# A gating unit's layer norm rows applied by VectorE instead of GpSimd, and weight loads issued at another place

**Profile.** How to read it: one execution, slowest core, us unless ns; L and a number is a source line. 1 busy time by engine, 2 the same in 40 slices (tenths; PEclk the granted TensorE clock), 3 DMA queues, 4 the chain that set the end, 5 groups by cost and what they waited for, 6 DMA issues and landing times.

```text
span 1755.6 us, 27147 instructions; the slowest of 8 cores (1743.3 to 1755.6 us)
## 1 busy us (share of the span) xinstructions
PE 1605.8 (91%) x8310; PEld 767.6 (44%) x8310; DVE 1202.0 (68%) x3536; ACT 642.8 (37%) x827; POOL 332.8 (19%) x491
## 2 busy tenths in 40 slices
PE   2788877989998999879999999999999999999995
PEld 0333433444444655544444444444444444444442
DVE  7836675665666646646547988767777777777877
ACT  2576255445444133666245440034101430044212
POOL 1000003566600004490820000000000000000100
PEclk9899998999999999999999999999999999999998
DMA  8853333445466273437581445544555455445735
GB/s 145 154 96 73 62 61 74 105 88 117 90 130 112 55 138 84 106 53 136 154 143 36 85 85 86 95 85 84 90 89 87 85 86 95 84 85 91 132 66 192
DMA packets 47548, 171.88 MB, mean 98 GB/s; under 512 B 6128, under 2 KB 7600, under 8 KB 42160
## 3 DMA queue, kind: packets, MB, share of 16 engines
q0 software_dynamic: 28912, 125.75, 42.5%
q1 hardware_dynamic: 18496, 44.39, 8.7%
HBM read 278.25 MB, written 17.60 MB: 169 GB/s over the span
## 4 chain that ended last, share of the span: by engine, by line
PE 73%; DVE 9%; ACT 6%; issue 4%; POOL 3%; DMA 3%; SPq 0%; DVEq 0%; ACTq 0%; POOLq 0%
PE PA L1001 21%; PE PB L1001 20%; PE PA L702 14%; PE PA L897 4%; ACT arena L1108 3%; PE PA L708 3%; PE PA L738 3%; DVE arena L1475 2%; DVE arena L1345 1%; PE PA L871 1%; DMA arena<-slabs 1%; POOL arena L528 1%; PE PB L897 1%; POOL arena L530 1%; DMA arena<-w_hist 1%
## 5 line engine op out<-in xcount | busy, mean ns | idle before, releaser
L702 PE MATMUL PA<-arena 128*128 128x512 bf16 x1728 | 398.0, 388 | 8.6 <-ACT arena L1122 8.6
L1001 PE MATMUL PA<-arena 128*128 128x512 bf16 x1792 | 395.0, 379 | 3.8 <-DMA arena<-slabs 2.2
L1001 PE MATMUL PB<-arena 128*128 128x512 bf16 x1664 | 366.2, 380 | 0.7 <-DVE arena L1826 0.7
L1001 PEld LDWEIGHTS PA<-arena 128*128 128x128 bf16 x1792 | 175.3, 98 | 216.5 <-issue 7.2
L1510 DVE SCALAR_TENSOR_TENSOR arena<-PB,arena 128x128 bf16<-128x128 f32 x896 | 193.8, 286 | 100.8 <-PE PB L631 100.8
L702 PEld LDWEIGHTS PA<-arena 128*128 128x128 bf16 x1728 | 168.9, 100 | 208.5 <-issue 27.9
L1001 PEld LDWEIGHTS PB<-arena 128*128 128x128 bf16 x1664 | 163.0, 98 | 198.4 <-issue 3.4
L1856 DVE TENSOR_TENSOR arena<-arena,PA 128x512 f32<-128x512 f32 x184 | 119.0, 682 | 35.3 <-PE PA L1001 28.4
L1475 DVE TENSOR_TENSOR arena<-arena 128x2048 bf16<-128x2048 bf16 (+1 forms) x108 | 81.9, 758 | 83.4 <-ACT arena L1108 74.3
L1108 ACT ACTIVATE arena<-arena 128x4096 bf16<-128x4096 bf16 x32 | 115.4, 3608 | 36.7 <-DMA arena<-xp 36.7
L738 PE MATMUL PA<-arena 128*128 128x512 bf16 x512 | 118.0, 384 | 4.1 <-DVE arena L1532 4.1
(11 more groups left out here) (249 smaller groups left out, 1974.3 us busy)
## 6 DMA issues: line engine op xcount, KB each, us to landing
arena<-slabs POOLq DMA_DIRECT2D x146, 512.0 KB, 6.2
arena<-xp POOLq DMA_DIRECT2D x32, 1024.0 KB, 9.5
arena<-w_uv POOLq DMA_DIRECT2D x4, 2048.0 KB, 17.7
arena<-xT SPq DMA_DIRECT2D x16, 512.0 KB, 13.2
yT<-arena SPq DMA_DIRECT2D x32, 256.0 KB, 2.4
tab<-arena SPq DMA_DIRECT2D x8, 768.0 KB, 7.4
arena<-tab SPq DMA_DIRECT2D x8, 768.0 KB, 5.7
arena<-w_hist POOLq DMA_DIRECT2D x4, 1024.0 KB, 25.6
```

Source lines behind the costliest of these rows:

```text
L702: i = e.matmul(bank[2 * (k % 2) + h], lhsT=xr[n % 4][:, 2048 * cc + 128 * kk:2048 * cc + 128 * kk + 128], rhs=Wssm[:, kk, 512 * h:512 * h ...
L1001: o = e.matmul(bank_of(u, m), lhsT=w_[:, i, :], rhs=X[:, i, :], start=(first and i == 0), stop=(i == 7), skip_group_check=not first)
```

**Old kernel.**

| | us |
|---|---|
| device time, median of 3 runs | 1759.57 (1758.7 to 1763.71) |
| device time of the profiled execution | 1757.16 |
| its span on the slowest core (core 7) | 1755.6 |
| PE busy | 1605.8 (91%) |
| DVE (VectorE) busy | 1202.0 (68%) |
| ACT (ScalarE) busy | 642.8 (37%) |
| POOL (GpSimd) busy | 332.8 (19%) |
| 740 to 760 us: PE, DVE, ACT, POOL busy | 17.86, 9.95, 13.01, 13.51 |
| 760 to 780 us | 16.27, 11.36, 10.00, 19.57 |
| 780 to 790 us | 6.79, 1.75, 6.95, 9.71 |
| 800 to 820 us | 20.00, 12.90, 11.60, 0.00 |

**Reference program.**

```python
def layernorm(x, g, b):
    xf = x.astype(jnp.float32)
    mu = jnp.mean(xf, axis=-1, keepdims=True)
    var = jnp.mean(jnp.square(xf - mu), axis=-1, keepdims=True)
    y = (xf - mu) * lax.rsqrt(var + EPS) * g.astype(jnp.float32) + b.astype(jnp.float32)
    return y.astype(x.dtype)

def s5_mixer(u, a_re, a_im, b_re, b_im, c_re, c_im, d, log_dt, glu_w, glu_b):
    ...
    y = jax.nn.gelu(y.reshape(bsz, seq, SSM_WIDTH))
    gate = jax.nn.sigmoid(y @ glu_w.astype(jnp.float32) + glu_b.astype(jnp.float32))
    return (y * gate).astype(dtype)

def sgu_mixer(z, ln_g, ln_b, w_s, b_s):
    bsz, seq, _ = z.shape
    u, v = jnp.split(jax.nn.gelu(z), 2, axis=-1)
    v = layernorm(v, ln_g, ln_b)
    v = v.reshape(bsz, seq // SGU_CHUNK, SGU_CHUNK, SGU_HEADS, SGU_HEAD_DIM)
    causal = jnp.tril(jnp.ones((SGU_CHUNK, SGU_CHUNK), dtype=bool))
    w = jnp.where(causal[None], w_s, jnp.zeros_like(w_s))
    mixed = jnp.einsum('hts,bcshd->bcthd', w, v) + b_s.T[:, :, None]
    return u * mixed.reshape(bsz, seq, SGU_WIDTH)

def reference(x, ...):
    h = rmsnorm(x, norm_mix_g[l]); z = h @ w_in[l]
    y_ssm, y_sgu = s5_mixer(z[..., :SSM_WIDTH], ...), sgu_mixer(z[..., SSM_WIDTH:], ...)
    x = x + concatenate([rmsnorm(y_ssm), rmsnorm(y_sgu)]) @ w_out[l]
    x = x + jnp.square(jax.nn.relu(rmsnorm(x) @ w_up[l])) @ w_down[l]
    return rmsnorm(x, norm_final_g)
```

**Change tried.** The factor and offset rows are applied by VectorE in its loop over groups: block 0 at group 28, block 1 at 29, blocks 2 and 3 at 30, blocks 4 to 7 at 31. GpSimd no longer does them; it issues the gate weights' loads as soon as 24 input groups are done. The first L881 waits for four blocks, the second for all eight. The mask product on `wmT` moves from group 26 to group 29.

```diff
--- before.py
+++ after.py
@@ -522,16 +522,9 @@
             e.dma_start(out=lnrows[:, 1, :], in_=rows_d[1:2, :].partition_broadcast(128).rearrange("p o f -> p (o f)")).then_inc(s_ln, 16)
             e.dma_start(out=A(44, 1024), in_=sguw_d[:, :]).then_inc(s_wm, 16)
             e.dma_start(out=smask, in_=smask_d[:, :]).then_inc(s_wm, 16)
-            e.wait_ge(s_ln, 32)
-            for c in range(8):
-                e.wait_ge(s_zn, c + 1)
-                e.tensor_tensor(out=zv[:, c, :], in0=zv[:, c, :], in1=lnrows[:, 0, :], op=ALU.mult).then_inc(s_zp, 1)
-                e.wait_ge(s_zp, 2 * c + 1)
-                e.tensor_tensor(out=zv[:, c, :], in0=zv[:, c, :], in1=lnrows[:, 1, :], op=ALU.add).then_inc(s_zp, 1)
-                if c == 3:
-                    e.wait_ge(s_uv, 24)
-                    for m in range(8):
-                        e.dma_start(out=glu[m], in_=glu_d[m].rearrange("p (k c) -> p k c", k=8)).then_inc(s_glw, 16)
+            e.wait_ge(s_uv, 24)
+            for m in range(8):
+                e.dma_start(out=glu[m], in_=glu_d[m].rearrange("p (k c) -> p k c", k=8)).then_inc(s_glw, 16)
 
             def slab(i):
                 e.dma_start(out=slot[slot_of[i]], in_=slabs_d[i]).then_inc(s_slot[slot_of[i]], 16)
@@ -874,7 +867,7 @@
                         gsum(ng - 3)
                 for cg in range(2):
                     if m == 0:
-                        e.wait_ge(s_zp, 16)
+                        e.wait_ge(s_zp, 8 * cg + 8)
                         e.wait_ge(s_wmd, 1)
                     else:
                         e.wait_ge(s_mxe, 2 * m - 1 + cg)
@@ -1638,6 +1631,7 @@
                     o = e.tensor_tensor(out=x4(Qb[b % 2][v]), in0=x4(T1b[b % 2]), in1=FF[:, v, gs, :].unsqueeze(2).broadcast_to([128, 4, 8, 16]), op=ALU.mult)
                 o.then_inc(s_Q, 1)
 
+            LN_AT = {28: (0,), 29: (1,), 30: (2, 3), 31: (4, 5, 6, 7)}
             hm1, hm2, hm3 = [A(58 + 0.5 * i, 128, F32).rearrange("p (v g) -> p v g", v=2) for i in range(3)]
             for n in range(32):
                 if 13 <= n <= 28:
@@ -1685,7 +1679,13 @@
                     mine()
                     for c in range(4 * hb, 4 * hb + 4):
                         e.tensor_scalar(out=zv[:, c, :], in0=zv[:, c, :], scalar1=mv_[:, c, 0:1], scalar2=mv_[:, c, 1:2], op0=ALU.subtract, op1=ALU.mult).then_inc(s_zn, 1)
-                if n == 26:
+                for c in LN_AT.get(n, ()):
+                    e.wait_ge(s_ln, 32)
+                    e.wait_ge(s_zn, c + 1)
+                    e.tensor_tensor(out=zv[:, c, :], in0=zv[:, c, :], in1=lnrows[:, 0, :], op=ALU.mult).then_inc(s_zp, 1)
+                    e.wait_ge(s_zp, 2 * c + 1)
+                    e.tensor_tensor(out=zv[:, c, :], in0=zv[:, c, :], in1=lnrows[:, 1, :], op=ALU.add).then_inc(s_zp, 1)
+                if n == 29:
                     e.wait_ge(s_wm, 32)
                     e.tensor_tensor(out=wmT, in0=wmT, in1=smask.unsqueeze(1).broadcast_to([128, 8, 128]), op=ALU.mult).then_inc(s_wmd, 1)
```

**Effect.** New time over old: 0.9957, so close to no change.

The change takes 1752.67 us in the median of 9 runs, against 1759.57 us for the kernel before in the same job: 6.9 us less. The ratio is 0.9957, with a 95% interval of 0.9941 to 0.9972. The span of the slowest core went from 1755.6 us (core 7) to 1747.0 us (core 6). Since spans of single cores of one kernel differ by some 10 us, the places are compared in a stretch that all cores share: from the first matmul of the input groups to the first of the output projection, on each core.

What follows compares the result with a forecast made beforehand. TensorE sets the pace where the change acts, but waits for others. Removing 5.9 us of product waits and 1.1 us ahead of L881 gives 7.0 us: 1759.6 - 7.0 = 1752.6 us, range 1749.0 to 1756.5 us.

Steps and rivals of the forecast that it cites:

- TensorE's four waits for the products, 5.9 us, go: Between 735 and 830 us, TensorE's four waits for VectorE's products at L1638, caused by GpSimd, vanish: 5.9 us gained.
- The wait of 1.1 us ahead of the position mixing goes: Ahead of L881, TensorE's 1.1 us wait for GpSimd's last layer norm addition vanishes, as VectorE finishes near 777 to 780 us.
- VectorE takes 11 to 14 us for the new work and is done before TensorE needs it: VectorE's 16 operations, 0.7 to 0.85 us each, end near 777 to 780 us; TensorE reaches L881 near 781.7 us.
- The 2.2 us behind ScalarE stay: Ahead of the gate matmuls, TensorE's 2.2 us wait stays, as ScalarE's copy starts behind TensorE's own transposes and moves with them.
- The earlier loads stay off the path: The gate weights are loaded earlier and stay off the path; no time was counted for them.
- The gain passes to the end: Behind the changed stretch TensorE is nearly full, so the 7.0 us gain should reach the kernel's end.
- The way to the other side: VectorE needs 2.2 us per operation, 35 us in all; L881 starts near 801 us, time near 1772 us; slower: chance 0.05.

**Why the prediction was right.**

The main cause of the gain is that GpSimd's layer norm operations, which read SBUF, no longer hold up VectorE's bf16 products with both operands in SBUF, for which TensorE waited. In the kernel before, a pair of products took up to 4.2 us beside GpSimd's work and 0.76 us without it, and TensorE lost 5.9 us in four waits on the slowest core, 4.7 us on the mean of the cores. With GpSimd's 16 operations kept but turned to a scratch tile for which no other compute engine waits, those waits stayed at 3.6 to 5.1 us per core; with the operations taken out, or replaced by memsets, they were gone and the stretch from the input groups to the output projection fell from 198.5 to 191.4 us, as in the change.

The Trainium skill, page "SBUF — State Buffer", section "Who interferes with whom", states the rule behind this: a VectorE instruction with two SBUF inputs contends with a GpSimd instruction that reads SBUF, and not with one that only writes it. The traces agree on both parts: 4.21 us for a pair beside reading operations, 0.76 us beside memsets. The same page of the Trainium skill, section "Summary: rules for kernel authors", adds that the second of the two to issue then fully blocks until the first has finished. The traces fit that: with GpSimd on the scratch tile, the slowed pair ended 0.28 us behind the end of a GpSimd operation (757.46 against 757.18 us). VectorE's addition with one operand in PSUM kept its 0.69 us beside the same work.

Point by point:

- *TensorE's four waits for the products, 5.9 us, go.* Right in the mechanism. The part of the kernel up to the gate fell by 5.9 us on the mean of the cores. That this is the predicted number to a tenth is luck: the 5.9 us were the waits of the slowest core, the eight cores' wait rows had 4.7 us on the mean ((4.5 + 4.5 + 3.2 + 5.0 + 4.5 + 4.8 + 5.1 + 5.9) / 8). The other 1.2 us came from terms that the prediction did not have: about 0.16 us more for each wait than its row lists, and, on three of the eight cores, an input group of 4.33 to 4.63 instead of 3.62 us behind the waits (granted clock 0.76 over 7 us on one of them).
- *The wait of 1.1 us ahead of the position mixing goes.* Right; it was 1.1 to 1.4 us on seven of the eight cores, and the part from the gate to the projection fell by 1.3 us.
- *VectorE takes 11 to 14 us for the new work and is done before TensorE needs it.* Right: 0.69 us per operation, 11.9 us in all with the mask product, done 3.6 us ahead of the position mixing. With the work on no engine at all the time relative to before was 0.9958, against 0.9957 with it on VectorE.
- *The 2.2 us behind ScalarE stay.* Nearly: 1.8 us after, on every core. On the seven other cores the wait was 1.8 us before as well; the slowest core alone had 2.2 us.
- *The earlier loads stay off the path.* Right in the change. Made alone, with the layer norm left on GpSimd, the earlier loads gave 0.9998: they end GpSimd's chain earlier (1.3 us won behind the gate) but close the gap in which one pair of products had been spared part of the slowing (1.4 us lost ahead of it).
- *The gain passes to the end.* Right: about 7.2 us in the stretch (5.9 + 1.3), 6.9 us at the end. The 4.0 us that the output projection waits for VectorE, behind its reciprocals, are there before and after.
- *The way to the other side: 2.2 us per operation on VectorE too.* It did not come: 0.69 us.

**What to carry to other kernels.**

Before moving work to GpSimd because it is idle, look at what VectorE does meanwhile: if it runs operations with two SBUF operands that another engine waits for, and GpSimd's operations read SBUF, every one of them can cost nearly a whole GpSimd operation more (1.93 of 2.12 us here). The sign in a profile is one instruction with two prices, here 0.76 and 4.2 us for the same pair, with the dear ones only where GpSimd is busy. Idle time of VectorE just behind its last urgent result is the place for the moved work, and a partial measure that only shifts GpSimd's work in time can give back elsewhere what it wins.

**What the runs showed of the hardware.**

- The price of meeting is set by GpSimd's operation and not by VectorE's: beside operations of 2.12 us a product of 512 columns took up to 2.35 instead of 0.42 us, and the mask product of 1024 columns took 2.61 instead of 0.68 us, 1.93 us more in both cases. GpSimd's own operations grew from 2.12 to at most 2.57 us on the slowest core of the kernel before.
- While GpSimd issued the eight loads, nothing like this was seen: with GpSimd's operations on a scratch tile, the pair that began beside the last operation ahead of the issues and ended beside them took 1.89 us in all, against 3.6 to 4.2 us for the others on that core.
